# Conditional transfers of expert weights, and projection units first in each step of a layer front

## The diff under test

Each transfer of a table block gets a condition: it is carried out only where the count of table blocks in use is over the block's place in the table; its semaphore is counted up in either case. The count is loaded into a register once, at the third quad. The matmuls are as before, and read what the slot holds. In the weave, TensorE alone now does a step's projection units ahead of its first phase, branch products and scan piece; in steps without a number of units (the last eight) nothing moves. ScalarE and VectorE keep their order.

```diff
--- before.py
+++ after.py
@@ -1110,11 +1110,15 @@
         q, r, half = n // 24, n % 24 // 8, n % 8 // 4
         return k.at("mm_13", 4 * q + 2 * r + half + 1) if r < 2 else k.at("mm_2", 2 * q + half + 1)
 
+    held = {}
+
     def quad(q):
         if q == NEAR // 4:
             e.wait_ge(*k.at("table", 2))
+            held["count"] = e.value_load(k.tab[0:1, NMORE:NMORE + 1], min_val=0, max_val=NMORE)
         if q >= NEAR // 4:
             xs = [e.value_load(k.tab[0:1, 4 * q - NEAR + j:4 * q - NEAR + j + 1], min_val=0, max_val=NEXP - 1) for j in range(4)]
+            filled = [held["count"] > 4 * q - NEAR + j for j in range(4)]
         for r, name in enumerate(("w1", "w3", "w2")):
             kt = 4 if r < 2 else 2
             for half in range(2):
@@ -1129,7 +1133,11 @@
 
                     w = a[name][4 * q + j:4 * q + j + 1] if q < NEAR // 4 else a[name][bass.ds(xs[j], 1)]
                     src = w.rearrange("a (p k) n -> p (a k) n", p=128)[:, kt * half:kt * half + kt, :]
-                    e.dma_start(half_slot(k, n, [128, kt, 2048 // kt]), src).then_inc(k.s(f"expert{n % HALVES}"), 16)
+                    home = half_slot(k, n, [128, kt, 2048 // kt])
+                    if q < NEAR // 4:
+                        e.dma_start(home, src).then_inc(k.s(f"expert{n % HALVES}"), 16)
+                    else:
+                        e.dma_start(home, src, cond=filled[j]).then_inc(k.s(f"expert{n % HALVES}"), 16)
 
     all_quads(k, e, quad)
 
@@ -1543,15 +1551,18 @@
 FIRST_BRANCH = [0] * 23 + [1, 1, 1, 1, 2, 2, 0]
 
 
-def weave(units, main, space, first_branch, settled=False):
+def weave(units, main, space, first_branch, settled=False, leading=False):
     units.upto("kpe1")
     for step, tiles in enumerate(TILES):
+        if leading and tiles:
+            units.more(tiles)
+            tiles = None
         main(*PHASES[2 * step])
         first_branch(step)
         space(*SPACE[step])
         if tiles:
             units.more(tiles)
-        else:
+        elif tiles == 0:
             units.upto("gate15")
         main(*PHASES[2 * step + 1])
         if settled:
@@ -1961,7 +1972,7 @@
         for m in first_branch_of(step):
             branch(0, m, ring)
 
-    weave(units, main, space, first_branch)
+    weave(units, main, space, first_branch, leading=True)
 
     emptied_by[4] = k.at("s5_y", 4 * l + 4)
     wide = Ring(e, [0, 1, 2, 3, 4, 5, 6], k.bank, emptied_by)
```

## The program it belongs to

```python
def _hier_moe(xt, w_grp, b_grp, w_er, b_er, w1, w3, w2):
    gp = jax.nn.softmax((xt @ w_grp + b_grp).astype(f32), axis=-1)
    g_p, g_idx = lax.top_k(gp, 1)
    el = (xt @ w_er + b_er).astype(f32).reshape(t, MOE_GROUPS, MOE_EXPERTS_PER_GROUP)
    ...
    e_p, e_loc = lax.top_k(ep, MOE_TOP_K)
    e_p = e_p / jnp.sum(e_p, axis=-1, keepdims=True)
    weights = g_p * e_p
    e_glob = g_idx * MOE_EXPERTS_PER_GROUP + e_loc
    ...
    def expert_block(args):
        xblk, e = args
        hdn = jax.nn.silu(xblk @ w1[e]) * (xblk @ w3[e])
        return hdn @ w2[e]

    yb = lax.map(expert_block, (xb, blk_e)).reshape(n_rows, d)
    return jnp.zeros_like(xt).at[buf_tok].add(yb * buf_w[:, None])

# the front of each of the two layers: one projection, cut into the inputs of three mixers and the gates
IN_SIZES = (MLA_Q_RANK, MLA_KV_RANK, MLA_ROPE,
            GLA_HEADS * GLA_DK, GLA_HEADS * GLA_DK, GLA_HEADS * GLA_DV, GLA_GATE_RANK, GLA_HEADS * GLA_DV,
            S5_CH,
            N_BRANCH * D_MODEL)
```

## Where the time went without the edit

| | |
|---|---|
| time, median of 3 runs | 2455.82 us (2455.66 to 2458.32) |
| profiled execution | 2451.44 us, span 2449.6 us |
| TensorE busy | 2076.0 us (85%) |
| VectorE busy | 1053.5 us (43%) |
| ScalarE busy | 716.2 us (29%) |
| granted TensorE clock, mean | 0.924 |
| chain that ended last | PE 55%, DMA 19%, SyncE's queue 14%, VectorE 7%, ScalarE 4% |
| bytes read from HBM | 628.69 MB |

### Profiler output for the unedited kernel

One profiled execution on the slowest core, in us unless ns is written; L12 is line 12 of the kernel. 1 busy time (PEld: TensorE's weight loads), 2 busy tenths in 40 slices (PEclk: granted clock), 3 DMA queues, 4 the chain that ended last, 5 costly groups with the idle time before them and its releaser, 6 DMA issues.

```text
span 2449.6 us, 30769 instructions
## 1 busy us (share of the span) xinstructions
PE 2076.0 (85%) x12383; PEld 1501.0 (61%) x12383; DVE 1053.5 (43%) x2134; ACT 716.2 (29%) x1178; POOL 30.6 (1%) x49
## 2 busy tenths in 40 slices
PE   7999999767667666767666699889999998899999
PEld 5987799433323333333333376668988856679887
DVE  3987666310011111100000157673775457754854
ACT  3547763100000000000000123642554225623542
POOL 0000000000000000000000200000000200000000
PEclk8999999888888878888888899999999999899999
DMA  9445755999999999999999843314445425223452
GB/s 345 173 147 207 207 172 187 402 419 420 419 420 420 420 419 420 420 419 420 419 420 419 321 118 126 121 35 172 172 174 204 117 79 180 78 104 138 178 201 86
DMA packets 174561, 631.79 MB, mean 258 GB/s; under 512 B 9856, under 2 KB 28832, under 8 KB 125264
## 3 DMA queue, kind: packets, MB, share of 16 engines
q1 hardware_dynamic: 173008, 628.48, 66.1%
q0 software_dynamic: 1408, 1.29, 0.3%
HBM read 628.69 MB, written 1.05 MB: 257 GB/s over the span
## 4 chain that ended last, share of the span: by engine, by line
PE 55%; DMA 19%; SPq 14%; DVE 7%; ACT 4%; issue 2%; DVEq 0%; ACTq 0%
PE pb L178 20%; DMA ring<-in_w 14%; SPq L1132 13%; PE pb L363 9%; PE pb L364 4%; PE pb L1216 4%; DMA ar<-in_w 3%; PE pb L579 1%; PE pb L581 1%; PE pb L580 1%; PE pb L458 1%; PE pb L459 1%; PE pb L457 1%; PE pb L214 1%; SPq L1117 1%
## 5 line engine op out<-in xcount | busy, mean ns | idle before, releaser
L178 PE MATMUL pb<-ar,ring 128*128 128x256 f32 x2400 | 539.1, 382 | 0.7 <-ACT ar L2247 0.4
L178 PEld LDWEIGHTS pb<-ar,ring 128*128 128x128 f32 x2400 | 449.6, 190 | 77.4 <-issue 11.5
L363 PE MATMUL pb<-act,parts 128*128 128x512 f32 x944 | 337.5, 399 | 0.0
L1216 PE MATMUL pb<-ring,ar 128*32 128x512 f32 x1448 | 246.8, 700 | 91.4 <-DMA ring<-in_w 71.0
L364 PE MATMUL pb<-act,parts 128*128 128x256 f32 x944 | 264.5, 280 | 0.0
L1242 PE MATMUL pb<-ring,ar 128*32 128x512 f32 x704 | 153.4, 860 | 73.1 <-DMA ring<-in_w 55.6
L363 PEld LDWEIGHTS pb<-act,parts 128*128 128x128 f32 x944 | 177.5, 188 | 39.8
L2071 DVE TENSOR_TENSOR parts<-ring,parts 128x2048 fp32r<-128x2048 f32 x72 | 161.7, 2287 | 85.7 <-ACT parts L2064 85.7
L1216 PEld LDWEIGHTS pb<-ring,ar 128*32 128x32 f32 x1448 | 64.1, 126 | 217.4 <-issue 216.8
L1445 DVE TENSOR_TENSOR ar<-ar,pb 128x512 f32<-128x512 f32 x16 | 11.0, 688 | 423.9 <-PE pb L1216 423.9
L1298 ACT ACTIVATE ar<-pb 128x512 f32<-128x512 f32 x16 | 9.6, 597 | 588.0 <-PE pb L1242 588.0
(11 more groups left out here) (419 smaller groups left out, 3098.1 us busy)
## 6 DMA issues: line engine op xcount, KB each, us to landing
ring<-in_w SPq DMA_DIRECT2D x269, 1024.0 KB, 26.9
ar<-in_w SPq DMA_DIRECT2D x115, 1024.0 KB, 26.9
ring<-in_w_in SPq DMA_DIRECT2D x36, 2048.0 KB, 8.9
ring<-in_w_ff SPq DMA_DIRECT2D x32, 2048.0 KB, 7.8
ring<-in_w_ada SPq DMA_DIRECT2D x12, 2048.0 KB, 14.3
ring<-in_w_ssm_out SPq DMA_DIRECT2D x4, 2048.0 KB, 9.3
ring<-in_w_out SPq DMA_DIRECT2D x4, 2048.0 KB, 7.8
ring<-in_w_cv_out SPq DMA_DIRECT2D x2, 2048.0 KB, 7.8
```

Source lines behind the costliest of these rows:

```text
L178: ins = e.matmul(out, l, r, start=(i == 0), stop=(i == len(pairs) - 1))
L363: e.matmul(p, wh, both, start=first, stop=False)
L1216: ins = e.matmul(k.pb[b][32 * j:32 * j + 32, :], v.xg[i][:, kt, 32 * j:32 * j + 32], w[j][:, m, :], start=(kt == 0), stop=(kt == 7))
```

## Timing with the edit

Run time went down by 1.3%.

| | before | after |
|---|---|---|
| median of the compared runs | 2457.07 us (2455.66 to 2463.8) | 2425.94 us (2424.84 to 2428.24) |
| profiled span | 2449.6 us | 2423.3 us |
| bytes moved | 631.79 MB | 625.50 MB |

Each side has four runs. The ratio is 0.9874 (95% interval 0.9852 to 0.9896): 31 us faster. The forecast was 2418 us.

A forecast was written before the change was run, and what follows sets the result against it. The prediction took DMA as the limit in the expert stage (420 GB/s, share 1.01). It summed 2455.8 - 33 (missing blocks) - 6 (fronts) = 2417, rounded to 2418 us, with a range of 2380 to 2446 us.

The forecast's parts named there:

- Transfers bound the expert stage, and a missing block is worth its 15 us: Expert stage: DMA at 420 GB/s is the limit, 60 us per group, so one missing block in a group saves 15 us.
- Five blocks missing, 33 us: Expert stage: six to nine empty experts less two or three extra blocks, about five missing, saving 18 + 15 = 33 us.
- Only the first missing block of a quad pays in full, as TensorE binds next: Expert stage: one missing block in a group saves 15 us, two to four only 18, as TensorE then binds.
- a quad without transfers: Expert stage: TensorE's products take 36.3 us plus an estimated 6 us of waits, about 42 us per group.
- The order in the fronts, 3 us each: Layer fronts: projection units ahead of TensorE's waits for VectorE fill part of them, saving 3 us per layer, 6 in all.

## Looking back

### Why the forecast of the time held, and which of its steps did not

**The main causes.** The 31 us are two gains of about equal size in two places: transfers left out in the last quad (four blocks computed side by side) of the expert stage, and projection units done first by TensorE in the two layer fronts. The conditions alone, TensorE's order as before, took 2441.88 us against 2458.94 us, 17.1 us less; the new order alone, with every transfer carried out, took 2442.38 us, 16.6 us less. Together 33.7 us, against the 31.1 us measured for the full change: they add up within the error, which is some 6 us for each.

**Transfers bound the expert stage, and a missing block is worth its 15 us: right.** The profile before showed 420 GB/s at a DMA share of 1.01 with TensorE busy 41 of 60 us, so six transfers of 1 MiB, 6.29 MB, are 15 us. After, TensorE's last wait for a transfer ended 15.1 us earlier, and the last combine (the products that add a quad's outputs to the tokens) began 16.7 us earlier. For one missing block the forecast had said 15 to 18 us. The other 1.5 us are the last w2 products: TensorE went from the first of them to the combine in 4.7 us instead of 6.2 us, none of it at the lower of its two clock levels (1.2 and 2.4 GHz). The shorter wait ahead of them, 2.51 us instead of 4.63 us, isn't shown to be the reason: in a variant with one block missing too (units first only in the first ten steps of a front), the wait was 2.13 us and the products took 6.2 us all the same.

**Five blocks missing, 33 us: wrong, and the largest error.** The number was an estimate from the sizes in the reference and an assumed unevenness. The moved bytes say one block: 631.79 - 625.50 = 6.29 MB. This term of the sum was 33 us, and the one block gave 16.7. The sum came out near the measured time partly by luck, because the term for the fronts, 6 us for both, missed the other way: it took 39 us off in all, and 31.1 were measured. (2455.8 - 33 - 6 is 2416.8; the forecast was put at 2418.)

**Only the first missing block of a quad pays in full, as TensorE binds next: right, with a term mis-sized.** From the combine of the quad ahead to the last one it was 51.7 us before, 34.9 with one block missing, 28.6 with two and 28.5 with all four, so two and four blocks gave 23.1 and 23.2 us, not 30 and 60. The forecast said 18 for both. It priced a quad without transfers at 42 us; it took 38.6. It had taken 5.28 us for each half of the w2 products from a row where TensorE had just waited 3.15 us for a transfer; without that wait both halves together ran in 7.1 us (from 1360.94 to 1368.01 us, where the wait of 0.91 us ahead of the combine began).

**The order in the fronts, 3 us each: right in direction, too small.** Measured alone, with every transfer carried out, the new order gave 16.6 us. The forecast counted waits only, and there it was about right: TensorE's idle time in a front fell from 22.1 to 16.5 us and from 19.8 to 17.0 us. Units now fill the 2.1 and 3.1 us that it had waited for VectorE behind the rope (the rotation of attention heads by position), and the waits for the attention probabilities fell from 8.9 to 6.0 us in the first front, while new waits of 3.3 us (for ScalarE, a bank to be emptied) and 2.0 us (for weights) came up. What it left out is the granted clock behind such waits. In the old order the same 32 products behind the first of these waits took 14.00 us in one front and 16.47 us in the other of one execution:

```profile
1469.21 1.08 PE L173 MATMUL pb<-const,ring 128*96 128x128 f32 x8 [2.08 <-DVE ring L2354]
1470.22 1.13 PE L1921 MATMUL pb<-ar 32*128 32x256 f32 x8
1471.28 14.00 PE L178 MATMUL pb<-ring,ar 128*128 128x512 f32 x32
```

```profile
1985.93 1.08 PE L173 MATMUL pb<-const,ring 128*96 128x128 f32 x8 [2.05 <-DVE ring L2354]
1986.94 2.00 PE L1921 MATMUL pb<-ar 32*128 32x256 f32 x8
1988.88 16.47 PE L178 MATMUL pb<-ring,ar 128*128 128x512 f32 x32
```

and the windows of 20 us around these places show the clock (behind POOL) at 1.00 and 0.83:

```profile
1463.70:1483.70 20.00, 17.92 (x61) 9.80 (x61) 15.28 (x33) 5.00 (x8) 0.00 (x0) 1.00 0.42 144
1979.80:1999.80 20.00, 17.95 (x55) 10.05 (x55) 12.93 (x28) 5.00 (x8) 0.00 (x0) 0.83 0.45 159
```

In the new order the two rope waits are gone, and in all four profiled fronts of it (with and without the conditions) the clock stayed within 0.01 of full for the first 160 us. The lower clock then came behind the waits that are left, and it cost time there too. Behind the new wait for ScalarE 16 products took 6.44 us; as many of the same shape took 3.62 us at the like place of the kernel before (which comes first):

```profile
1564.07 3.62 PE L178 MATMUL pb<-ar,ring 128*128 128x256 f32 x16
```

```profile
1547.87 6.44 PE L178 MATMUL pb<-ar,ring 128*128 128x256 f32 x16 [3.26 <-ACT ar L2164]
```

The eight profiled fronts in the old order (before, the conditions alone, two and four blocks missing) took 332.0 to 341.2 us, all with 19.8 to 22.6 us of idle time; the four in the new order took 331.1 to 331.5 us. The means are 337.4 us (21.3 idle, 316.1 busy) and 331.3 us (16.7 idle, 314.6 busy). For the two fronts of an execution that is 12.2 us: 9.3 of idle time, and 2.9 by which the same products ran faster. The order's second effect is that the time varies less. The kernel before spread over 18.4 us in ten runs, the new order alone over 2.2 us in five.

The Trainium skill, page "TensorE: Matmul & The Clock Gate", section "What's actually happening", says that the clock has two levels, that activity of the array raises it and idleness lets it fall, and that one kernel shows different numbers of slow matmuls from run to run, as the phase of the activity monitor against the kernel isn't fixed. The rows agree in that the same wait of 2 us was followed by 14.00 us in one place and 16.47 us in the other; they don't show why.

**Which steps of the weave gave it.** With the conditions, and units first only in the ten steps up to the end of the rope, the kernel took 2425.44 us, the full change's time; with units first only in the steps behind them 2435.15 us. So the first ten steps, those whose move takes the rope's waits away, are enough for the gain, and moving units in the later steps too added nothing measurable to it.

**What stays open.** Of the 16.6 us the profiled fronts show 12.2, of which 9.3 are idle time and 2.9 the clock, and these are four executions in the old order and two in the new. The other 4.4 us lie in executions without a profile: the profiled one of the kernel before took 2451.44 us, and the median of its ten other runs is 2458.94 us. That the clock makes up this part is likely but not shown; it rests on their spread and on a mean clock over the whole kernel that is lower where the time is longer (0.925 at 2449.79 us, 0.916 at 2468.18 us). A run in which the waits were filled and the clock fell all the same was not made. Whether the late steps give a few us by themselves, as 2435.15 us against the 2441.88 us of the conditions alone suggests, is also open.

### What to carry to other kernels

A saving that depends on the data must be priced with the data: the price of one missing block was read from the profile within 2 us, the number of missing blocks was guessed at five and was one. Ask also where the next engine binds: here the first skipped block of the last quad paid 16.8 us, the second 6.3, the next two together 0.1. On an engine that is over 90% busy a wait of 2 or 3 us can cost more than itself, because the work behind it may run at the lower clock: one of 2.05 us was followed by products that took 16.47 us instead of 14.00. Independent work moved ahead of such waits saved 16.6 us here, where idle time fell by some 9 us. Look also for the new waits that the move makes, as the clock can fall behind them too. The runs lay closer together with the whole move (2.2 us against 18.4), less so with units first in ten steps only (8.3 us).

### What was not expected of the hardware

- A transfer whose condition is false takes no bandwidth: six of them free 15.1 us in a stage at 420 GB/s. Its semaphore still counts up, since every wait on it was released, also with all 24 transfers of a quad skipped. The issue rows and the line "HBM read" of the profile count it as if it had run; the moved bytes (625.50, 619.21 and 606.63 MB for one, two and four blocks) do not.
- TensorE's clock after the same 2 us wait in the same kernel was 1.00 in one front and 0.83 in the other, and first fronts in the old order with the same idle time, 22.0 to 22.1 us, took 332.0 to 338.5 us. A wait of 2.20 us at the same place of the second front, with units first only in the later steps, was followed by 14.00 us for the same 32 products.
